# Hybrid decoder block on one core: routing worked out on chip, and a down product of three single-pass products whose weights are split just ahead of the next expert's

## The chip, the core and the metric

The kernel runs on one core of a Trainium2 chip, as one program. The metric is the device time of one execution in microseconds (us). TensorE multiplies, VectorE (DVE), ScalarE (ACT) and GpSimd (POOL) work elementwise, SyncE (SP) issues most of the DMAs; the engines run on their own and wait for each other through semaphores.

## The reference

One decoder layer over 2048 tokens of width 1024. The first half (projections, dilated attention, a state-space branch, a gated merge) is changed only at its end. The second half is a hierarchical mixture of experts: each token picks one of 4 groups, then 2 of the 8 experts in it, and each expert (there are 32) is a gated product of width 512. Cut to what matters:

```
x = x + gt1 * rms_norm(y, g_post_mix)
h = rms_norm(x, g_pre_ffn) * (1 + sc2) + sh2
g_sel = top_k(h @ w_rg + b_rg, 1); top_v, top_i = top_k(e_in, 2)
expert_ids = g_sel * 8 + top_i                       # 2 per token, 4096 assignments
padded = (counts + 127) // 128 * 128                 # every expert's rows in blocks of 128
y_blk = (silu(x_blk @ w1[e]) * (x_blk @ w3[e])) @ w2[e]   # 128x1024 @ 1024x512 twice, @ 512x1024
out[token] += weight * y_blk[row]
x = x + gt2 * rms_norm(out, g_post_ffn)
```

## The kernel before

Stages follow each other with a barrier between: modulation (with tables of the state-space branch), projection, state space, attention, **merge** (`stage_merge`), **route** (`stage_route`), **experts** (`stage_experts`), output. All data is float32. A product can be one float32 product, which TensorE runs as two instructions a tile, or be split by hand: each operand is rounded to the fp32r type by ScalarE ("hi"), the rest is subtracted by VectorE ("lo"), and three fp32r products (hi by hi, lo by hi, hi by lo) are added in PSUM.

**Merge** handles 16 tiles of 128 tokens; step s does the branch products of tile s, the output product of tile s-1 and the router of tile s-2. It stores the normalised rows (`xn`) to memory, and the scale and shift (`acol`, `bcol`) are applied afterwards, by 8 ScalarE instructions a tile (L1551) on the way out of the transposes. SyncE loads the next inputs when `mg` is written (`m_d`).

**Route** picks the experts on VectorE in a chain of small instructions, gets each assignment's place in its expert by two TensorE products with a triangle and with ones, and then GpSimd scatters token numbers into a table in memory by 32 indirect DMAs (L1734), which SyncE reads back (L1744) as `rowtok`: for each block of 128 rows, which tokens it gathers. VectorE meanwhile writes a table `blk` with a row of numbers per block (side of the weight buffer, whether a new expert starts: JOB, counts to wait for).

**Experts** goes over the blocks. Every engine runs the same loop (`pairs`, `body(n)`), its waits taken from `blk`. With the inputs of this case the 32 experts have 49 blocks, rounded up to 50. Of the experts but the last, 19 have one block, 7 have two, 5 have three; the last has one, which with the rounding is followed by one more. The order of blocks per expert, 0 to 31, is 1 1 3 1 1 1 1 1 3 1 2 3 3 2 2 3 1 2 1 2 2 2 1 1 1 1 1 1 1 1 1 1. In `body(n)`:

- TensorE: gate and up products (L2063, 24 fp32r matmuls each, w1 and w3 split), the transposes of the next block's rows (`turn(n+1)`, L2029), the down product of the block before (`down(n-1)`, L2045, 8 float32 products of 128x128 by 128x512, 16 instructions), the transposes of the activations (L2074).
- ScalarE: silu, its half of the scaling of the next rows (L2100) and their hi part (L2105); where JOB is set (the first block of an expert) the hi parts of the **next** expert's w1 and w3, in 4 pieces of 128x2048 (L2117); then the output of block n-1 (L2111).
- VectorE: the product with silu (L2161), the other half of the scaling (L2148), the lo part of the rows (L2145), where JOB is set the 4 lo pieces (L2153), then the copy of the transposed activations (L2169) that the down product reads.
- SyncE: w1, w3 (L1979) and w2 (L1983), 2 MB each, two experts ahead, into two sides; `GpSimd` gathers the rows of the next block.

## Time and profile before

| | us |
|---|---|
| median of 3 runs | 3755.09 |
| range of the runs | 3748.82 to 3768.8 |
| the profiled execution | 3778.58 |
| its span, first to last instruction | 3776.9 |

The profiled execution is 23.5 us slower than the median; its span is 1.7 us shorter than its own time. Over the span TensorE is busy 81%, VectorE 41%, ScalarE 30%, GpSimd 9%. The stages that the change touches stand at 1743 to 2469 (merge), 2469 to 2554 (route), 2554 to 3659 (experts) and 3659 to the end (output). A row of a timeline gives the start, the duration, the engine, the line and the operation, what is written and read, how many instructions were merged in it, and in brackets the engine's idle time before it and what ended it. A TensorE instruction's duration contains its pipeline, so neighbouring ones overlap; its real price is the distance between two starts.

### The profile page before, as it was taken

Reading aid. Unit: us, or ns where it says so; the run is one execution under the profiler, and the core shown is the slowest. Engines: PE = TensorE matmul, PEld = TensorE weight load, DVE = VectorE, ACT = ScalarE, POOL = GpSimd, SP = SyncE. Lnnn points to the kernel's source line nnn. Section 1 sums busy time; section 2 is a strip of 40 time slices with the busy share of each in tenths; the row PEclk is TensorE's granted clock in tenths of the full one; section 3 lists DMA queues with packets and bytes.
Section 4 is the critical chain, followed back from the end, with each engine's and each line's share of the span. In section 5 each row is a group of like instructions: output and inputs, shape, how many; then the busy total and the mean of one; then the engine's idle time right before and its main releaser. Section 6 shows DMA issues by size and latency. Waiting matters only on the chain. (4 is left out here: it accounts for less than half of the span.)

```text
span 3776.9 us, 45665 instructions
## 1 busy us (share of the span) xinstructions
PE 3054.9 (81%) x13436; PEld 2093.3 (55%) x13437; DVE 1564.2 (41%) x3299; ACT 1143.0 (30%) x2241; POOL 355.6 (9%) x455
## 2 busy tenths in 40 slices
PE   4575999899967888886888888804989999998860
PEld 0124888688856555553555555503656666665540
DVE  6814222311114555544544444253454433545536
ACT  1122000211111566542322232203344333434433
POOL 4300111011100000000000000030000000000014
PEclk8787999999988888857889998856999999999985
DMA  6856112411257333335222222039586455767848
GB/s 188 250 200 206 67 70 79 140 67 67 76 189 263 99 95 101 107 93 188 101 79 92 87 95 78 28 12 328 199 304 220 172 183 189 267 231 292 303 150 290
DMA packets 260533, 589.77 MB, mean 156 GB/s; under 512 B 56643, under 2 KB 95555, under 8 KB 253548
## 3 DMA queue, kind: packets, MB, share of 16 engines
q1 hardware_dynamic: 231836, 499.83, 39.2%
q0 software_dynamic: 16816, 56.52, 4.3%
q10 hardware_dynamic: 11808, 32.51, 2.2%
q8 instruction: 38, 0.62, 0.1%
q14 instruction: 35, 0.29, 0.0%
HBM read 459.34 MB, written 142.57 MB: 159 GB/s over the span
## 5 line engine op out<-in xcount | busy, mean ns | idle before, releaser
L783 PE MATMUL pso<-w_in_hi,h_hi 128*128 128x512 f32 x1024 | 405.0, 395 | 20.6 <-issue 14.6
L783 PE MATMUL pso<-w_in_lo,h_hi 128*128 128x512 f32 x1024 | 401.2, 392 | 0.0
L783 PE MATMUL pso<-w_in_hi,h_lo 128*128 128x512 f32 x1024 | 401.1, 392 | 0.0
L2045 PE MATMUL ps_y<-w_sb,actT 128*128 x800 | 357.2, 600 | 8.5 <-DVE actT L2169 8.5
L2153 DVE TENSOR_TENSOR w_lo<-w_lo,w_hi (+1 forms) x128 | 284.7, 2286 | 103.3 <-ACT w_hi L2117 103.3
L2117 ACT ACTIVATE w_hi<-w_lo (+1 forms) x128 | 233.9, 1898 | 172.9 <-DMA w_lo<-in_w_dram 172.9
L2045 PEld LDWEIGHTS ps_y<-w_sb,actT 128*128 128x128 f32 x800 | 149.9, 192 | 180.4 <-issue 180.4
L2063 PE MATMUL ps_g<-w_hi,xgT_hi 128*128 x400 | 171.3, 428 | 83.4 <-DVE w_lo L2153 83.4
L783 PEld LDWEIGHTS pso<-w_in_hi,h_hi 128*128 128x128 f32 x1024 | 194.0, 189 | 63.5 <-issue 17.3
L1106 ACT ACTIVATE probs<-probs,negmax 128x256 f32<-128x256 f32 (+1 forms) x384 | 173.2, 453 | 160.7 <-DVE negmax L1065 160.0
L783 PEld LDWEIGHTS pso<-w_in_lo,h_hi 128*128 128x128 f32 x1024 | 193.7, 189 | 40.9
L783 PEld LDWEIGHTS pso<-w_in_hi,h_lo 128*128 128x128 f32 x1024 | 194.1, 190 | 39.2
L2161 DVE TENSOR_TENSOR act<-act,ps_u 128x512 f32<-128x512 f32 x50 | 34.4, 688 | 345.5 <-PE ps_u L2063 340.5
L826 DVE TENSOR_SCALAR h_exact<-pst,acol,bcol 128x128 f32<-128x128 f32 x256 | 84.5, 402 | 220.3 <-PE pst L776 219.8
L590 PE MATMUL ps_mod_row<-wmod,scol 128*1 128x512 f32 x192 | 104.7, 687 | 85.5 <-DMA wmod<-in_w_mod_dram 85.5
L2063 PE MATMUL ps_g<-w_hi,xgT_lo 128*128 x400 | 165.6, 414 | 0.0
L2063 PE MATMUL ps_g<-w_lo,xgT_hi 128*128 x400 | 164.8, 412 | 0.0
L2063 PE MATMUL ps_u<-w_hi,xgT_hi 128*128 x400 | 158.6, 396 | 0.0
L2063 PE MATMUL ps_u<-w_lo,xgT_hi 128*128 x400 | 158.5, 396 | 0.0
L2063 PE MATMUL ps_u<-w_hi,xgT_lo 128*128 x400 | 158.5, 396 | 0.0
L759 POOL TENSOR_TENSOR h_lo<-h_exact,h_hi 128x1024 fp32r<-128x1024 f32 x32 | 76.6, 2392 | 835.7 <-ACT h_hi L729 835.7
L1430 PE MATMUL psBS<-w_branch_s,sT 128*128 128x512 f32 x256 | 145.4, 732 | 11.0 <-ACT sT L1509 11.0
(352 smaller groups left out, 5134.7 us busy)
## 6 DMA issues: line engine op xcount, KB each, us to landing
w_lo<-in_w_dram SPq DMA_DIRECT2D x64, 2048.0 KB, 15.1
w_sb<-in_w_dram SPq DMA_DIRECT2D x32, 2048.0 KB, 8.5
s_yb<-yo ACTq DMA_DIRECT2D x50, 512.0 KB, 6.3
wmod<-in_w_mod_dram SPq DMA_DIRECT2D x48, 512.0 KB, 5.5
qk<-s_qkvu SPq DMA_DIRECT2D x48, 512.0 KB, 3.8
rec<-s_rec SPq DMA_DIRECT2D x32, 704.0 KB, 4.2
xt<-in_x_dram SPq DMA_DIRECT2D x32, 512.0 KB, 5.3
w_raw<-in_w_in_dram SPq DMA_DIRECT2D x32, 512.0 KB, 5.5
```

The costliest lines, as they stand in the source:

```text
L590: mm = nc.tensor.matmul(psw[0:1, h, :], scol[:, k:k + 1], wm[j % NWB][:, 512 * h:512 * h + 512], start=k == 0, stop=k == KD - 1)
L759: nc.gpsimd.tensor_tensor(hl[b][:, :, :], h[:, :, :], hh[b][:, :, :], ALU.subtract).then_inc(lo_d, 1)
L783: mm = nc.tensor.matmul(pso[n][:, :], a[b][:, k, :], w[:, k, cols], start=k == 0 and m == 0, stop=k == KD - 1 and m == 2)
L826: v.tensor_scalar(h[:, k, :], pst[k // 4][:, k % 4, :], g["acol"][:, 0, k:k + 1], g["bcol"][:, 0, k:k + 1], ALU.mult, ALU.add).then_inc(ht, 1)
L1106: e = nc.scalar.activation(pr[m % 4][:, h, k0:], pr[m % 4][:, h, k0:], ACT.Exp, bias=nm[m % 4][:, h:h + 1], accum_out=osb[r][:, AW + NH + ...
L1430: mm = nc.tensor.matmul(o_[:, h, 0:n], xT_[:, k, :], w_[:, k, 512 * h:512 * h + n], start=k == 0, stop=k == w_.shape[1] - 1)
L2045: mm = nc.tensor.matmul(psY[:, h, :], aT[:, k, :], w2[:, ds(side, 1), k, 512 * h:512 * h + 512].rearrange("p a n -> p (a n)"), start=k == ...
L2063: mm = nc.tensor.matmul(o[:, :], xp[:, k, :], wp[:, ds(side, 1), m, k, :].rearrange("p a n -> p (a n)"), start=k == 0 and q == 0, stop=k = ...
L2117: nc.scalar.activation(piece(hi13, side, j), piece(lo13, side, j).bitcast(F32), ACT.Copy).then_inc(hi_d, 1)
L2153: v.tensor_tensor(piece(lo13, side, j), piece(lo13, side, j).bitcast(F32), piece(hi13, side, j), ALU.subtract).then_inc(lo_d, 1)
L2161: v.tensor_tensor(ac[:, :], ac[:, :], psU[:, :], ALU.mult).then_inc(ac_d, 1)
```

## The change

1. **Route on chip.** The table of rows is made by 32 small float32 products (`at_row` by `in_blk`, 64 columns) that add up in one PSUM bank, and is copied to `rowtok`; the scatters, the table in memory and its read-back are gone. Every expert gets at least one block, so that expert numbers alone say which weights come next. The buffers of w1 and w3 (`expert_buffers`) now exist from this stage on: SyncE loads the first two experts' w1 and w3 at its start, ScalarE and VectorE split the first one, GpSimd gathers block 0. Most rows of `blk` come straight from the block's expert number, which drops seven VectorE instructions over 2048 elements a partition and adds one.
2. **Scale and shift in merge.** `xn` is stored scaled and shifted, by two VectorE instructions over rows (`arow`, `brow`), which 16 float32 products and two copies build at the start of the stage. The 8 small ScalarE instructions a tile become 2 copies of 128x512. In experts the scaling of gathered rows goes: 2 copies and 2 subtractions of 128x512 straight from PSUM.
3. **Down product in three fp32r products** (24 matmuls a block in place of 16 float32 instructions). Activations get a hi part (ScalarE) and a lo part (VectorE). w2 has one raw buffer and one hi and lo each. Its split is in 2 pieces of 128x2048 in the first block of its expert, ahead of the next expert's w1 and w3, and behind `down(n-1)`, which still reads the old parts.
4. **Buffers.** One `xg` and one `yo` instead of two, `mg` gone (merge sums in place, so SyncE's next loads wait for the transposes, `m_tp`), the gate rows `grow` stored to memory at the end of modulation and loaded again where they are used. The 14 stores of zeros move from the start of SyncE's program in experts to its end.

```diff
@@ stage_merge, SyncE and VectorE
-                        sp.wait_ge(m_d, s + 1)
+                        sp.wait_ge(m_tp, 2 * s + 2)
                         load_oyg(s + 2, b)
...
-                    v.tensor_scalar(xn[b][:, :], x1[b][:, :], st["rstd2"][:, 0:1], None, ALU.mult).then_inc(xn_d, 1)
+                    did(v.scalar_tensor_tensor(out=xn[b][:, :], in0=x1[b][:, :], scalar=st["rstd2"][:, 0:1], in1=arow[:, :],
+                                               op0=ALU.mult, op1=ALU.mult), xs_d, t + 1)
+                    v.tensor_tensor(xn[b][:, :], xn[b][:, :], brow[:, :], ALU.add).then_inc(xn_d, 1)
@@ stage_route, TensorE
+                for j in range(2 * NT):
+                    pe.wait_ge(atd, j + 1)
+                    nc.tensor.matmul(ps_r[:, :], at_row[:, j % NA, :], in_blk[:, j // NT, j % NT, :],
+                                     start=j == 0, stop=j == 2 * NT - 1).then_inc(row_mm, 1)
@@ stage_experts, SyncE
+                def rank(r, b):
+                    sp.wait_ge(w2l_d, W2_PIECES * r)
+                    load_w2(r)
+                    start = entry(sp, R_START, r, 1, NBLK)
+                    for m, used in enumerate((g_mm, u_mm)):
+                        sp.wait_ge(used, start)
+                        load_w13(sp, A, E, r + 1, b, m)
@@ TensorE, down
-                            mm = nc.tensor.matmul(psY[:, h, :], aT[:, k, :],
-                                                  w2[:, ds(side, 1), k, 512 * h:512 * h + 512].rearrange("p a n -> p (a n)"),
-                                                  start=k == 0, stop=k == KE - 1)
+                            if h == 0 and k % (KE // W2_PIECES) == 0:
+                                j = k * W2_PIECES // KE
+                                pe.wait_ge(w2l_d, n_split + j if j else n_split)
+                            for q, (a, w) in enumerate(((aTh, w2h), (aTl, w2h), (aTh, w2l))):
+                                mm = nc.tensor.matmul(psY[:, h, :], a[:, k, :], w[:, k, 512 * h:512 * h + 512],
+                                                      start=k == 0 and q == 0, stop=k == KE - 1 and q == 2)
@@ ScalarE, body
                     with act.If(job > 0):
-                        act.wait_ge(w13_in[0], next_a)
-                        act.wait_ge(w13_in[1], next_b)
-                        split_hi(other)
+                        if past(n, 1):
+                            act.wait_ge(y_mm, n)
+                        act.wait_ge(w2_in, w2_n)
+                        split_w2()
+                        for m in ("w1_in", "w3_in"):
+                            act.wait_ge(E[m][0], next_a)
+                            act.wait_ge(E[m][1], next_b)
+                        split_hi(nc, E, other)
                     if past(n, 1):
-                        output(n - 1, i + b - 1, 1 - b)
+                        output(n - 1)
+                    act.wait_ge(a_tp, n + 1)
+                    if past(n, 1):
+                        act.wait_ge(y_mm, n)
+                    nc.scalar.activation(aTh[:, :, :], psA[:, :, :], ACT.Copy).then_inc(ah_d, 1)
@@ VectorE, body
                     with v.If(job > 0):
-                        split_lo(other, n_hi + PIECES - 1)
-                    v.wait_ge(a_tp, n + 1)
-                    if past(n, 1):
-                        v.wait_ge(y_mm, n)
-                    v.tensor_copy(aT[:, :, :], psA[:, :, :]).then_inc(a_T, 1)
+                        split_w2_lo(n_w2)
+                        split_lo(v, E, other, n_hi + PIECES - 1)
+                    v.wait_ge(ah_d, n + 1)
+                    v.tensor_tensor(aTl[:, :, :], psA[:, :, :], aTh[:, :, :], ALU.subtract).then_inc(a_T, 1)
```

ScalarE in the loop of experts, from silu to the transposed activations, before (`w13_hi` is the hi part of w1 and w3, `yo0` the output of the block before):

```order
L2125 ACTIVATE act<-ps_g 128x512
...
L2100 ACTIVATE xgT_exact<-ps_xT0,bcol,acol 128x128 x4
...
L2105 ACTIVATE xgT_hi<-xgT_exact 128x1024
L2127 COMPARE_AND_BRANCH
L2117 ISA
L2117 ACTIVATE w13_hi<-w13_lo 128x2048
...
L2111 ACTIVATE yo0<-ps_y 128x1024
```

and of the change:

```order
L2155 ACTIVATE act<-ps_g 128x512
...
L2134 ACTIVATE xgT_hi<-ps_xT0 128x512
...
L2134 ACTIVATE xgT_hi<-ps_xT1 128x512
L2157 COMPARE_AND_BRANCH
L2146 ACTIVATE w2_hi<-w2_raw 128x2048 x2
L1720 ISA
L1720 ACTIVATE w13_hi<-w13_lo 128x2048
...
L2140 ACTIVATE yo<-ps_y 128x1024
...
L2171 ACTIVATE actT_hi<-ps_aT 128x512
```

Two pieces of w2 now stand between the rows and the first of the four pieces of w1 and w3 (the other three are left out in both).

VectorE at the same place, before:

```order
L2161 TENSOR_TENSOR act<-act,ps_u 128x512
...
L2148 TENSOR_SCALAR xgT_exact<-ps_xT1,acol,bcol 128x128 x4
...
L2145 TENSOR_TENSOR xgT_lo<-xgT_exact,xgT_hi 128x1024
L2164 COMPARE_AND_BRANCH
...
L2153 TENSOR_TENSOR w13_lo<-w13_lo,w13_hi 128x2048
```

and of the change:

```order
L2196 TENSOR_TENSOR act<-act,ps_u 128x512
...
L2183 TENSOR_TENSOR xgT_lo<-ps_xT1,xgT_hi 128x512
L2198 COMPARE_AND_BRANCH
L2188 TENSOR_TENSOR w2_lo<-w2_raw,w2_hi 128x2048
...
L2188 TENSOR_TENSOR w2_lo<-w2_raw,w2_hi 128x2048
...
L1726 TENSOR_TENSOR w13_lo<-w13_lo,w13_hi 128x2048
...
L2202 TENSOR_TENSOR actT_lo<-ps_aT,actT_hi 128x512
```

The lo part of the activations, which the down product needs, stands behind six pieces where the copy stood behind four.

## Rows read from the trace of the kernel before

**Rows 1.** Stretches: start:end, length, busy of PE, PEld, DVE, ACT, POOL, clock, DMA.

```profile
2200.00:2300.00 100.00, 89.18 (x318) 55.32 (x318) 40.49 (x65) 27.56 (x53) 0.00 (x0) 0.91 0.26 95
...
2470.00:2555.00 85.00, 3.75 (x4) 1.18 (x4) 44.73 (x120) 1.75 (x3) 36.65 (x41) 0.52 0.40 1
2555.00:2590.00 35.00, 4.24 (x13) 3.39 (x14) 7.33 (x8) 11.04 (x10) 3.86 (x8) 0.50 0.96 358
2700.00:2800.00 100.00, 86.36 (x323) 59.30 (x322) 49.70 (x44) 46.36 (x45) 5.40 (x12) 0.93 0.82 301
3000.00:3100.00 100.00, 100.00 (x394) 68.83 (x393) 37.57 (x44) 35.23 (x44) 6.75 (x15) 1.00 0.54 190
```

**Rows 2.** Page, groups: count | busy, mean ns of one | idle before, released by.

```profile
L2063 PE MATMUL ps_g<-w_hi,xgT_hi 128*128 x400 | 171.3, 428 | 83.4 <-DVE w_lo L2153 83.4
```

**Rows 3.** Timeline of PE, experts, where it never waits.

```profile
2712.43 1.04 PE L2029 MATMUL ps_xT<-ident,xg 128*128 128x128 f32 x8
2713.31 7.03 PE L2045 MATMUL ps_y<-w_sb,actT 128*128 x16
2720.18 0.60 PE L2074 MATMUL ps_aT<-ident,act 128*128 128x128 f32 x4
2731.86 1.04 PE L2029 MATMUL ps_xT<-ident,xg 128*128 128x128 f32 x8
...
3028.70 0.39 PE L2063 MATMUL ps_u<-w_hi,xgT_lo 128*128 x1
3028.93 0.40 PE L2063 MATMUL ps_u<-w_lo,xgT_hi 128*128 x1
```

**Rows 4.** Timeline of SP, ACT, DVE, PE around a wait at a one-block expert.

```profile
2720.37 0.37 SPq L1983 DMA_DIRECT2D w_sb<-in_w_dram  x1
...
2742.33 7.31 ACT L2117 ACTIVATE w_hi<-w_lo  x4 [6.89 <-DMA w_lo<-in_w_dram]
...
2744.39 8.90 DVE L2153 TENSOR_TENSOR w_lo<-w_lo,w_hi  x4 [7.70 <-ACT w_hi L2117]
...
2746.94 0.79 PE L2063 MATMUL ps_g<-w_hi,xgT_hi 128*128 x1 [6.74 <-DVE w_lo L2153]
...
2760.48 1.04 PE L2029 MATMUL ps_xT<-ident,xg 128*128 128x128 f32 x8
```

**Rows 5.** Timeline of PE around a short wait of the down product.

```profile
2931.86 8.82 PE L2045 MATMUL ps_y<-w_sb,actT 128*128 x16 [2.00 <-DVE actT L2169]
```

**Rows 6.** Timeline from the router to the first product; last, the end chain's start.

```profile
2465.59 3.63 PE L1470 MATMUL psBS<-w_router,x2T 128*128 128x36 f32 x16 [2.15 <-ACT x2T L1551]
...
2480.48 0.69 DVE L1774 TENSOR_TENSOR r_OHs<-r_OH 128x512 f32<-128x512 f32 x1
...
2543.56 0.97 POOL L1734 DMA_INDIRECT s_row_tok<-r_tok,dest  x1 [0.30 <-issue]
...
2587.73 0.79 PE L2063 MATMUL ps_g<-w_hi,xgT_hi 128*128 x1 [25.84 <-DVE w_lo L2153]
...
3659.15 0.97 POOL yr L2215
```

**Rows 7.** Timeline of merge: its first VectorE row, then two steps'; DMA issues there.

```profile
1747.76 0.17 DVE L1579 TENSOR_TENSOR mx_all<-o_in 128x8 f32<-128x8 f32 x1 [13.69 <-DMA o_in<-s_o]
...
2216.03 0.75 DVE L1635 TENSOR_SCALAR xn<-x,st_rstd 128x1024 f32<-128x1024 f32 x1
...
2258.05 0.75 DVE L1635 TENSOR_SCALAR xn<-x,st_rstd 128x1024 f32<-128x1024 f32 x1
...
2262.34 2.91 ACT L1551 ACTIVATE x2T<-psT,bcol,acol 128x128 f32<-128x128 f32 x8 [2.28 <-PE psT L1423]
...
o_in<-s_o SPq DMA_DIRECT2D x33, 264.0 KB, 3.0
```

**Rows 8.** Timeline of PE and SP at the end of modulation.

```profile
280.58 2.08 PE L610 MATMUL ps_mod_row<-ident,gcol 128*128 128x128 f32 x8 [3.63 <-DVE gcol L634]
...
279.93 22.37 SPq L188 DMA_DIRECT2D s_rec<-s_kpad  x16
```

More of the change, by code:

```diff
@@ L1714, in stage_route @@
-        zd = c.sem("r_zero")
-        rows = S["row_tok"]
+        OH = sb("OH", [P, 2, NGR, EPG, NT])
+        oh, upto, before = (sb(n, [P, NE, NT]) for n in ("oh", "upto", "before"))
+        rank = sb("rank", [P, NE, NT])
+        nb, first, st0 = (sb(n, [P, NE]) for n in ("nb", "first", "st0"))
+        cum = sb("cum", [P, P])
+        cum_c = sb("cum_c", [P, 1])
+        ended = sb("ended", [P, NBLK])
+        be, hf = sb("be", [P, NBLK]), sb("hf", [P, NBLK])
+        tab = sb("tab", [P, META + 1, NBLK])
@@ new lines, in _ @@
+                v.tensor_scalar(ended[:, :], iq[:, 0:NBLK], cum_c[:, 0:1], None, ALU.is_ge).then_inc(endd, 1)
+                for k in range(2):
+                    tt(both[k], both[k], rank[:, :, :], ALU.mult)
+                    did(v.tensor_reduce(dest_f[:, k, :], both[k].rearrange("p e t -> p t e"), AX_X, ALU.add))
+                floor(dblk[:, :, :], dest_f[:, :, :], 1.0 / P, -0.5 + 0.5 / P)
+                did(v.scalar_tensor_tensor(out=doff[:, :, :], in0=dblk[:, :, :], scalar=-float(P), in1=dest_f[:, :, :],
+                                           op0=ALU.mult, op1=ALU.add))
```

490 lines of the change are left out of this document (241 added, 249 removed).

## The prediction

> **What bounds the kernel now.** I read the busy shares first, then the stretches, then who waits for whom in each stage. The shares say little, since the stages have different limits. Between 3000 and 3100 us TensorE is busy throughout at the full clock (granted clock 1.00, the 2.4 GHz level): there the expert stage is bound by TensorE. Between 2700 and 2800 us it is busy 86%, at 301 GB/s of DMA. Before the experts lie 85 us (2470 to 2555) in which TensorE does almost nothing, and 35 us in which the DMA engines work at 0.96 of their time and TensorE still waits [rows 1].
>
> In the expert stage all waits of the gate product are for the lo part of w1 and w3: 83.4 us in 9 waits [rows 2], of which 25.84 are the very first [rows 6]. 400 matmuls of 8 a block make 50 blocks. The last wait is therefore, in this order, routing, then TensorE's own work, and at one-block experts the arrival and split of the next weights. VectorE and ScalarE are busy half their time, but only because their work for a new expert comes in a burst: 7.31 us on ScalarE and 8.90 on VectorE [rows 4]. Whether such a burst is free depends on where in the block it starts, and this is what the change moves.
>
> **A block of experts.** Starts of neighbouring fp32r matmuls are 0.233 us apart [rows 3]. Gate and up are 48 of them: 11.2 us. From the transposes of rows (2712.43) to the down product is 0.88, the float32 down product takes 6.87 (2713.31 to 2720.18), and the next block's transposes of rows start at 2731.86, so a block takes 19.43 us [rows 3], of which 0.48 are the transposes of the activations. In the changed kernel the down product is 24 x 0.233 = 5.6. An undisturbed block then takes 18.15: 1.26 less, or 63 us over 50 blocks if nothing else waits.
>
> **The split ahead.** In an expert's first block ScalarE now waits for `down(n-1)`, then does 2 pieces of w2 and 4 of w1 and w3; VectorE follows. Count from the start of the gate product, t. `down(n-1)` ends at t + 11.2 + 0.88 + 5.6 = 17.7. ScalarE starts about 0.25 later (nearest step: 2.06 us lie between ScalarE's first piece and VectorE's, of which 1.83, a quarter of 7.31, are the piece). VectorE starts at 17.95 + 2.06 = 20.0 and takes 8.90 / 4 = 2.225 a piece. Two pieces of w2 end at 24.45, then comes the first of w1; the gate product follows 2.55 behind VectorE's start (2744.39 to 2746.94 [rows 4]). So the next gate product, if it belongs to the next expert, starts at t + 27.0. TensorE's own work ended at 18.15: it waits 8.85 us. Before, the burst started without waiting for the down product, and its first piece was ready near the end of it.
>
> In an expert with more blocks the next gate product needs nothing new, but `down(n)` needs the lo part of the activations, which stands on VectorE behind all six pieces: 20.0 + 6 x 2.225 = 33.35, plus 0.7 for itself and 0.15 of signal, 34.2. TensorE arrives there at 18.15 + 12.1 = 30.2, and waits 4.0.
>
> **The clock after a wait.** After the 6.74 us wait the gate and up products take 2746.94 to 2760.48, 13.54 us in place of 11.2: 2.3 more [rows 4]. Even a 2.00 us wait makes the down product 8.82 in place of 7.03, 1.8 more [rows 5]. I take 2.4 after 8.85 and 2.0 after 4.0; the bounds are none (a wait may fall luckily) and 3 and 2.5. *TensorE: Matmul & The Clock Gate* of the Trainium skill (section "Why this matters for your kernels") asks for no gaps between bursts of matmuls, as the array then falls to the slow level: by that rule this change, which shortens the work and lengthens the gap, gives time back. The rows above agree.
>
> **Sum of the expert stage**, from the first gate product to the first instruction of output. The 19 one-block experts ahead of the last: 18 x 29.4 = 529, and the first of all, which has no down product ahead of it (t + 11.2 + 0.9 + 1.2 for the rows, then the same 2.06 + 4.45 + 2.55, and 2.4 of clock), 25. Seven of two blocks: 2 x 18.15 + 4.0 + 2.0 = 42.3 each, 296. Five of three: 60.5 each, 302. The last two blocks up to the second's end 42.3, the final down product with its wait, copy and store 18 (5.6 + 2 clock + 1.3 + 6 + barrier): 60. Together 1212. Before it is 3659.15 - 2587.73 = 1071.4 [rows 6]. **+141 us.** With no clock price it would be +70, with the high one +160.
>
> Are the weights there in time? w2 of an expert and w1, w3 of the next are issued when the split of w2 before is done, 2.5 us before t. Before, the three together took from 2720.37 to 2742.33, 22.0 us [rows 4]. ScalarE asks for w2 at 17.95 and w1, w3 at 21.6, that is 20.4 and 24.1 us after the issue: 2 us to spare. The single `xg` and `yo` have a block's time each and cost nothing. The zero stores, now last, lie beside the last blocks.
>
> **Route.** The one-hot sum ends at 2481.2 [rows 6]; more POOL fills ahead move it by about 1.6. Then on VectorE: a scan (nearest row, 0.69 for 512 elements; taken 1.7), six operations over 512 elements at 0.69, one over 2048 at 2.29, some 15 small ones at 0.2, and 1.5 of waits for the rank product: 12.5, to 2495.3. The 32 products: the router's 8 take 3.63 us at the low clock [rows 6], 0.45 each, so 14.5, to 2509.8. After it the rest of the table (20 x 0.22), the gates (1.5) and the lo pieces of expert 0 (8.9), 2525 with a copy. With a barrier of 1.5 and the transposes and split of block 0 (4.5) the first gate product starts at 2531. It was 2587.73: **-56 us**. Bounds: the products at 0.25 each instead (-62), or at twice 0.45 and a slow scan (-38).
>
> **Merge.** Per tile the 8 small ScalarE instructions (2.91 us) become two that end after 1.15: the router product, which waits for them, comes 1.7 earlier. `xn` costs 1.28 + 1.22 in place of 0.75, 1.75 later at 2260.6, still ahead of ScalarE's 2262.34 [rows 7]. For 14 tiles -24; for the last two the longer `xn` cancels it. SyncE's loads now wait for `m_tp`, about 24 us later in a step of 42.0 (2216.03 to 2258.05); they land 3.0 us after issue [rows 7], before `combine` needs them by my count, with 2 to 5 us in hand against TensorE. At the start `combine` waits for the two rows: 16 products at 2.08 us per 4 [rows 8] and two copies of 1.25 give 11.5 us from 1743, so 1754 in place of 1747.76 [rows 7]: +7. Together **-17**, bounds -30 and +20.
>
> **Modulation and output.** SyncE's last work is the stores up to 302 us [rows 8]; the 1 MB store of the gate rows behind them and its landing add 4 us. In output the load of 512 KB is covered by the first gathers. **+4.**
>
> **Sum:** 141 - 56 - 17 + 4 = +72. On the profiled execution's 3778.6 that is 3851; on the median of 3755.1, **3827 us**.
>
> **Rivals.**
> - *The clock is not lost in experts* (waits of the same length, full speed behind them): -70, 3757, no change. Against it: every wait of 2 us and more that I looked at was followed by slow matmuls [rows 4, 5].
> - *The clock is granted throughout, merge too*: at a mean grant of 0.91 between the levels 0.5 and 1.0, merge runs 18% of each 42 us step at the low clock [rows 1, 7], 7.6 us, worth 3.8 a tile. If the shorter gap in front of the router product frees it, and experts keep theirs, another -60: 3698, faster. It decides from the point where a gap of 8.85 us leaves the next matmuls 0.233 apart, which no row shows.
> - *The weights come late*: if the three transfers take 25 us and not 22, each of 19 one-block experts waits 3 us more: +57, 3884. For it: only 2 us in hand. Against it: a one-block expert's 7.3 MB (three times 2.1, rows in, rows out) in 29.4 us is 250 GB/s, below the 301 of now [rows 1]. *DMA: Bandwidth & Descriptors* of the Trainium skill (section "Bandwidth") puts the memory side at about 358 GB/s a core; the trace has exactly 358 in the stretch at 2555 [rows 1], so 7.3 MB can't take under 20.5 us, which lies below my 27 and leaves this rival to latency alone.
> - *Merge's late loads stall `combine`*: 3 us a tile and the 24 not gained: +66, 3893.
> - *Route is not shortened*: the 32 products with their row building go one after the other through two engines at over 1 us each (a matmul, a signal and a VectorE instruction): +20 on the sum, 3847 to 3860.
>
> **Chances.** Forecast 0.62 (own range 3795 to 3860), clock in experts 0.07, clock throughout 0.04, late weights 0.10, merge 0.06, route 0.07, rest 0.04. The range takes in the high side up to late weights and the low side down to most of the clock rival: 3765 to 3885. A measurement of this kernel can tell about 0.5%, 19 us, from no change. Faster than 3736: 0.06. Within 19 us: 0.10. Slower: 0.84.
>
> **What would show it.** TensorE idle before the gate product of an expert that follows a one-block one near 8.9 us, released by VectorE's lo piece; idle of about 4 us before the down product, released by `actT_lo`; starts of one-block experts 29 us apart, where a pair took 19.43 and 28.62 before, 24.0 on average [rows 3, 4]. ScalarE's first piece of w2 right behind the down product, not behind a DMA (else the weights are late). First gate product near 2520 of the new trace (2531 less merge, plus modulation). Steps of merge 40.3 apart. I am wrong if the split of w2 starts before the down product ends, or if the gaps leave the clock alone.

## The result and the profile after

The kernel before took 3764.31 us (median of 8 runs, 3748.82 to 3773.25), the changed one 3781.27 (8 runs, 3769.62 to 3798.16). The ratio is 1.0055, 95% interval 1.0029 to 1.0080: **slower by 0.3 to 0.8%**, 11 to 30 us. The forecast was +72 us, a time of 3827. The median moved the way that was forecast, but by 17 us, which is less than the 19 us that the prediction named as indistinguishable from no change. The stages show which term of the sum was off.

I cut both profiled executions at the same five events: first matmul of merge, last addition of logits, first gate product, first gather of the output, end.

| stage | before | after | difference | forecast |
|---|---|---|---|---|
| ahead of merge | 1748.5 | 1732.3 | -16.2 | +4 (with output) |
| merge | 720.8 | 648.9 | **-71.9** | **-17** |
| route | 118.5 | 61.7 | -56.7 | -56 |
| experts | 1071.4 | 1204.8 | +133.3 | +141 |
| output | 117.8 | 120.4 | +2.6 | (see above) |
| span | 3776.9 | 3768.0 | -8.9 | +72 |

The first line is not the change's. In fourteen further profiled executions, thirteen of them of variants that have the changed kernel's code there, this part took 1733 to 1758 us, without any order by kernel; before_2copies, which has the code of before there, took 1733. Without it the four stages give +7, the timed runs +17 to +21 in the middle; the remaining 10 us are of the size by which single executions differ. The profiled execution of after is the fastest of its eight.

Experts first. The windows of one step of a one-block expert, of merge, and of the whole stage of experts (start:end, length, busy us of PE, PEld, DVE, ACT, POOL, then granted clock, DMA share, GB/s):

```profile
2583.76:2613.21 29.45, 20.96 (x85) 16.81 (x85) 15.88 (x11) 14.11 (x12) 1.35 (x3) 0.79 0.70 248
1880.00:2080.00 200.00, 182.13 (x696) 112.81 (x695) 106.44 (x163) 55.35 (x95) 0.00 (x0) 1.00 0.27 93
2443.00:3648.00 1205.00, 978.33 (x4200) 789.22 (x4200) 554.99 (x392) 511.78 (x444) 92.88 (x152) 0.90 0.59 209
```

TensorE's work in the experts shrank, from 998 us to 978, and its waits grew. The gate product's own row in the page, which answers to [rows 2], and the row of TensorE's waits for the down product:

```profile
L2105 PE MATMUL ps_g<-w_hi,xgT_hi 128*128 x400 | 182.7, 457 | 164.4 <-DVE w_lo L1726 161.6
```

```profile
PE ps_y L2088 <- DVE actT_lo L2202: 56.3, 14, 12.2
```

161.6 us in 19 waits where 83.4 stood in 9, and 56.3 us in 14 waits (most of them 3.4 us) where the down product of before waited 8.5 us in 5. The timeline of one such step, PE, then ACT, DVE and SP, answers to [rows 4]:

```profile
2583.76 0.79 PE L2105 MATMUL ps_g<-w_hi,xgT_hi 128*128 x1 [8.48 <-DVE w_lo L1726]
2597.78 1.03 PE L2071 MATMUL ps_xT<-ident,xg 128*128 128x128 f32 x8
...
2604.12 0.60 PE L2116 MATMUL ps_aT<-ident,act 128*128 128x128 f32 x4
2613.21 0.79 PE L2105 MATMUL ps_g<-w_hi,xgT_hi 128*128 x1 [8.48 <-DVE w_lo L1726]
...
2604.32 3.71 ACT L2146 ACTIVATE w_hi<-w_raw 128x2048 fp32r<-128x2048 f32 x2 [4.82 <-PE ps_y L2088]
2607.94 7.29 ACT L1720 ACTIVATE w_hi<-w_lo  x4
...
2606.26 4.49 DVE L2188 TENSOR_TENSOR w_lo<-w_raw,w_hi 128x2048 fp32r<-128x2048 f32 x2 [5.93 <-ACT w_hi L2146]
2610.67 8.89 DVE L1726 TENSOR_TENSOR w_lo<-w_lo,w_hi  x4
...
2581.34 0.37 SPq L2027 DMA_DIRECT2D w_raw<-in_w_dram  x1
2582.74 2.41 SPq L1732 DMA_DIRECT2D w_lo<-in_w_dram  x2
```

ScalarE starts on w2 right when the down product ends and is held by it, not by a DMA (w2 had been issued 23 us earlier); the gate product starts 2.54 us behind the first lo piece's start at 2610.67, and TensorE has waited 8.48. From the gate product to the transposes of rows it takes 14.02 us, where 11.2 are undisturbed. This is the forecast picture, row by row.

In merge, the steps are 37.6 us apart and the clock is 1.00. Before, the inner steps were 43.0 apart on average (42.0 in the pair of [rows 7]). One step's passage of light work on TensorE, before:

```profile
2219.87 1.04 PE L1423 MATMUL psT<-ident,xn 128*128 128x128 f32 x8
2223.47 1.98 PE L1470 MATMUL psBS<-w_router,x2T 128*128 128x36 f32 x16 [2.56 <-ACT x2T L1551]
...
2229.12 9.03 PE L1430 MATMUL psBS<-w_branch_s,sT 128*128 128x512 f32 x16 [0.69 <-ACT sT L1509]
```

and after:

```profile
2081.81 1.04 PE L1433 MATMUL psT<-ident,xn 128*128 128x128 f32 x8
2083.59 1.98 PE L1488 MATMUL psBS<-w_router,x2T 128*128 128x36 f32 x16 [0.74 <-ACT x2T L1568]
...
2088.78 7.13 PE L1440 MATMUL psBS<-w_branch_s,sT 128*128 128x512 f32 x16 [0.69 <-ACT sT L1528]
```

The wait before the router product fell by 1.82 us, as forecast (1.7). But the branch product behind it, the same 16 matmuls, fell too, from 9.03 to 7.13, and from the start of the router product to the start of the branch product it is 5.19 us where it was 5.65.

In route, the end of the logits, the 32 rows and the lo pieces of expert 0 on VectorE, then the products of the rows and the first gate product on TensorE, answer to [rows 6]:

```profile
2381.17 0.19 DVE L1629 TENSOR_TENSOR logits<-psBS,b_router 128x36 f32<-128x36 f32 x1 [6.38 <-PE psBS L1488]
...
2406.85 11.35 DVE L1930 TENSOR_SCALAR r_at_row<-r_iq,r_doff,r_tok 128x128 f32<-128x128 f32 x32
...
2427.79 8.89 DVE L1726 TENSOR_TENSOR w_lo<-w_lo,w_hi 128x2048 fp32r<-128x2048 f32 x4
...
2407.33 13.89 PE L1840 MATMUL ps_rows<-r_in_blk,r_at_row 128*128 128x64 f32 x64 [6.53 <-DVE r_at_row L1930]
...
2442.89 0.79 PE L2105 MATMUL ps_g<-w_hi,xgT_hi 128*128 x1 [1.51 <-DVE xgT_lo L2183]
```

### The profile page after: what moved, and what is told of

Same layout as the page of the kernel before. It is cut to its first block and busy times, and to the rows that moved or that the text cites. A ratio compares the mean times of both kernels' runs of the same rounds, so it can differ in the third digit from the quotient of the medians.

```text
span 3768.0 us, 46060 instructions
## 1 busy us (share of the span) xinstructions
PE 2983.4 (79%) x13938; PEld 2185.0 (58%) x13939; DVE 1666.2 (44%) x3224; ACT 1190.5 (32%) x2110; POOL 346.1 (9%) x427
## 5 line engine op out<-in xcount | busy, mean ns | idle before, releaser
L2105 PE MATMUL ps_g<-w_hi,xgT_hi 128*128 x400 | 182.7, 457 | 164.4 <-DVE w_lo L1726 161.6
L1726 DVE TENSOR_TENSOR w_lo<-w_lo,w_hi (+1 forms) x132 | 293.4, 2284 | 10.3 <-ACT w_hi L1720 10.3
L2188 DVE TENSOR_TENSOR w_lo<-w_raw,w_hi 128x2048 fp32r<-128x2048 f32 x64 | 143.8, 2289 | 185.3 <-ACT w_hi L2146 185.3
L2088 PE MATMUL ps_y<-w_hi,actT_hi 128*128 128x512 f32 x400 | 170.7, 427 | 56.3 <-DVE actT_lo L2202 56.3
L2105 PEld LDWEIGHTS ps_g<-w_hi,xgT_hi 128*128 128x128 f32 x400 | 86.8, 217 | 189.2 <-issue 169.5
L2105 PE MATMUL ps_g<-w_hi,xgT_lo 128*128 x400 | 175.8, 440 | 0.0
L2146 ACT ACTIVATE w_hi<-w_raw 128x2048 fp32r<-128x2048 f32 x64 | 118.9, 1905 | 149.8 <-PE ps_y L2088 149.8
L2088 PE MATMUL ps_y<-w_lo,actT_hi 128*128 128x512 f32 x400 | 165.5, 414 | 0.0
L2088 PE MATMUL ps_y<-w_hi,actT_lo 128*128 128x512 f32 x400 | 165.2, 413 | 0.0
L735 ACT ACTIVATE h_hi<-h_exact 128x1024 fp32r<-128x1024 f32 x32 | 33.9, 1060 | 400.4 <-DVE h_exact L832 400.4
```

Source lines behind the costliest of these rows:

```text
L735: nc.scalar.activation(hh[b][:, :, :], h[:, :, :], ACT.Copy).then_inc(hi_d, 1)
L1726: v.tensor_tensor(w13_piece(E["lo13"], side, j), w13_piece(E["lo13"], side, j).bitcast(F32), w13_piece(E["hi13"], side, j), ALU.subtract). ...
L2088: mm = nc.tensor.matmul(psY[:, h, :], a[:, k, :], w[:, k, 512 * h:512 * h + 512], start=k == 0 and q == 0, stop=k == KE - 1 and q == 2)
L2105: mm = nc.tensor.matmul(o[:, :], xp[:, k, :], wp[:, ds(side, 1), m, k, :].rearrange("p a n -> p (a n)"), start=k == 0 and q == 0, stop=k = ...
L2146: nc.scalar.activation(w2_piece(w2h, j), w2_piece(w2r, j), ACT.Copy).then_inc(w2h_d, 1)
L2188: v.tensor_tensor(w2_piece(w2l, j), w2_piece(w2r, j), w2_piece(w2h, j), ALU.subtract).then_inc(w2l_d, 1)
```

## The experiments

Stages of the profiled execution in us, median of the timed runs and ratio to the kernel before on the same chip. The kernel before had medians of 3754.7 to 3770.1 from chip to chip, so rows are compared by their ratios, and differences of medians hold to some 10 us. All that is not named is as in the changed kernel.

| kernel | merge | experts | median | ratio, 95% interval |
|---|---|---|---|---|
| before | 720.8 | 1071.4 | 3764.3 | |
| changed | 648.9 | 1204.8 | 3781.3 | 1.0055, 1.0029 to 1.0080 |
| swap_both | 649.0 | 966.9 | 3550.5 | 0.9455, 0.9434 to 0.9476 |
| swap_engines | 648.8 | 1293.7 | 3869.1 | 1.0303, 1.0273 to 1.0334 |
| swap_loads | 654.9 | 1204.6 | 3786.0 | 1.0051, 1.0031 to 1.0072 |
| f32down | 654.8 | 1080.8 | 3667.3 | 0.9756, 0.9734 to 0.9778 |
| f32down_loads | 653.2 | 1007.8 | 3585.8 | 0.9527, 0.9498 to 0.9556 |
| swap_both_again | 653.2 | 968.3 | 3554.4 | 0.9452, 0.9434 to 0.9471 |
| swap_tail | 648.6 | 934.5 | 3506.8 | 0.9334, 0.9312 to 0.9357 |
| gap_warm | 648.6 | 1211.5 | 3793.0 | 1.0103, 1.0065 to 1.0141 |
| merge8 | 672.6 | 1206.8 | 3805.5 | 1.0123, 1.0100 to 1.0146 |
| merge16 | 691.1 | 1206.7 | 3818.4 | 1.0178, 1.0134 to 1.0221 |
| merge16_warm | 671.4 | 1206.0 | 3808.7 | 1.0153, 1.0109 to 1.0197 |
| merge8_warm | 674.5 | 1201.8 | 3819.5 | 1.0152, 1.0096 to 1.0209 |
| merge2_warm | 657.4 | 1206.1 | 3784.1 | one run |
| before_2copies | 646.7 | (other routing) | 3644.7 | not comparable |

### Experts: is it the order or the work?

The theory: the split of w2 is no burden in itself; the loss comes from w1 and w3 standing behind it, and it behind the down product. The rival: six pieces per expert are too much for the two engines in any order.

**swap_both** turns the order on all three engines.

```diff
@@ SyncE, rank
-                    sp.wait_ge(w2l_d, W2_PIECES * r)
-                    load_w2(r)
                     start = entry(sp, R_START, r, 1, NBLK)
                     for m, used in enumerate((g_mm, u_mm)):
                         sp.wait_ge(used, start)
                         load_w13(sp, A, E, r + 1, b, m)
+                    sp.wait_ge(w2l_d, W2_PIECES * r)
+                    load_w2(r)
@@ ScalarE, body (VectorE likewise)
                     with act.If(job > 0):
-                        if past(n, 1):
-                            act.wait_ge(y_mm, n)
-                        act.wait_ge(w2_in, w2_n)
-                        split_w2()
                         for m in ("w1_in", "w3_in"):
                             act.wait_ge(E[m][0], next_a)
                             act.wait_ge(E[m][1], next_b)
                         split_hi(nc, E, other)
+                        if past(n, 1):
+                            act.wait_ge(y_mm, n)
+                        act.wait_ge(w2_in, w2_n)
+                        split_w2()
```

> The changed kernel, but in an expert's first block the next expert's w1 and w3 are split ahead of the expert's own w2 (ScalarE, VectorE), and SyncE loads them ahead of w2. Theory 1 (the experts' +133 us come from the order: w1 and w3 stand behind a wait for the down product): the idle of 8.5 us before each gate product that follows a one-block expert and the wait for actT_lo go; one-block experts come down to what the transfers allow, 22.0 us for the three of before or a little more, 24; a block in an expert of several takes 18.15. Experts stage (first gate product to first load of output): 18 x 24 + 25 + 7 x 36.3 + 5 x 54.5 + 54 = 1037 us in place of 1204.8, total about 3615. Rival (the split of w2 itself is what VectorE and the clock can't carry, in any order): one-block experts stay at 27 or more, experts over 1090, total over 3665.

Measured: 3550.48, 5.5% faster than before, experts 966.9. The gate product's row in the page of swap_both, then ScalarE in one of its one-block experts and the gate product that follows:

```profile
L2105 PE MATMUL ps_g<-w_hi,xgT_hi 128*128 x400 | 164.4, 411 | 14.3 <-DVE w_lo L1726 12.8
```

```profile
3236.10 7.32 ACT L1720 ACTIVATE w_hi<-w_lo  x4 [0.18 <-issue]
3243.49 3.73 ACT L2146 ACTIVATE w_hi<-w_raw 128x2048 fp32r<-128x2048 f32 x2
...
3260.36 0.49 PE L2105 MATMUL ps_g<-w_hi,xgT_hi 128*128 x1 [1.34 <-DVE w_lo L1726]
```

161.6 us of waits have become 12.8. Blocks stand 18.05 us apart wherever TensorE does not wait (18.15 in the forecast's count), and no one-block expert takes more than 20.2, far under the 24 that I took from the kernel before as the price of the transfers. The work is the same, so the order is the cause; the rival is out.

**swap_engines** leaves SyncE's order as it is in the changed kernel. Its diff is the second half of the one above.

> As the run before it, but SyncE keeps the order of the changed kernel: w2 of the expert ahead of w1 and w3 of the next, which so wait for the split of the w2 before. Theory 1: waits for w1 and w3 on ScalarE take the place of the wait for the down product; one-block experts about 27 us, experts stage about 1090, total about 3666. Rival (the order of the transfers doesn't matter, only that on the engines): as swap_both within 10 us.

Measured: 3869.05, experts 1293.7. Both expectations missed. ScalarE and TensorE at a one-block expert:

```profile
2670.24 5.51 ACT L1720 ACTIVATE w_hi<-w_lo  x3 [16.75 <-DMA w_lo<-in_w_dram]
```

```profile
2674.85 0.79 PE L2105 MATMUL ps_g<-w_hi,xgT_hi 128*128 x1 [16.14 <-DVE w_lo L1726]
```

SyncE holds w1 and w3 until the w2 before is split (`w2l_d`), and that split now stands behind w1 and w3 themselves. A loop has closed: load, split of w1 and w3, split of w2, next load, about 36 us a round. I had counted the load's delay but not that the condition for it had moved too.

**swap_loads** has the first half of the diff alone.

> The changed kernel, but only SyncE's order is turned: the next expert's w1 and w3 are loaded ahead of the expert's w2, while the engines still split w2 first. If the order on the engines is the cause of the 8.5 us (theory 1), it stays: the w2 that ScalarE then waits for is issued behind w1 and w3 but had 20 us, so the idle stays 8.5 or grows by what w2 comes later; experts 1204.8 to 1260, total 3781 to 3837. Rival (the order of the loads alone would do): experts near the 966.9 of swap_both, total 3545.

Measured: 3786.02, experts 1204.6, the waits again 8.48 and 8.49. SyncE's order alone changes nothing, the engines' order alone makes it worse, both together take 238 us off the experts. In the changed kernel the limit is the split, and in swap_engines the load.

**f32down** puts the float32 down product back, with its two-sided w2 (`w2_sb`) and its loads, and keeps the rest of the change.

```diff
-                            for q, (a, w) in enumerate(((aTh, w2h), (aTl, w2h), (aTh, w2l))):
-                                mm = nc.tensor.matmul(psY[:, h, :], a[:, k, :], w[:, k, 512 * h:512 * h + 512],
-                                                      start=k == 0 and q == 0, stop=k == KE - 1 and q == 2)
+                            mm = nc.tensor.matmul(psY[:, h, :], aT[:, k, :],
+                                                  w2[:, ds(side, 1), k, 512 * h:512 * h + 512].rearrange("p a n -> p (a n)"),
+                                                  start=k == 0, stop=k == KE - 1)
```

> The changed kernel with the float32 down product and the two-sided w2 of before; routing on chip, the rows of gains, the new merge stay. Theory (the +133 us of the experts hang on the split of w2 alone): experts stage back to 1071 less the first wait of 25.84 that routing now hides, about 1046 to 1071; total 3781 - 134 to 3781 - 159, 3622 to 3647. Rival (part of the loss comes from the single xg and yo or from the affine moved to merge): experts stage over 1085.

Measured: 3667.32, experts 1080.8: 20 us over the top of what I expected for the time, 10 over that for the stage. The first wait of 25.84, which made the lower bounds, lies ahead of the first gate product and so in route, not in experts. It does not explain the upper bounds, from which it was not taken off: 10 us are the stage itself, 6 are merge, where this execution lost the clock in two steps, and the rest stays open. Against 1071.4 of before the stage is nearly as it was: the single `xg` and `yo` and the move of scale and shift cost 9 us at most, taken together. So 124 of the +133 us hang on the down product in three parts and the split of w2 that it needs.

The steps of one-block experts still go 26.5 and 21.8 in turn. ScalarE and SyncE there:

```profile
2621.43 7.31 ACT L1720 ACTIVATE w_hi<-w_lo  x4 [8.78 <-DMA w_lo<-in_w_dram]
```

```profile
2599.44 0.37 SPq L2022 DMA_DIRECT2D w_sb<-in_w_dram  x1
2600.72 3.62 SPq L1732 DMA_DIRECT2D w_lo<-in_w_dram  x2
```

ScalarE waits for the w1 and w3 that were issued at 2600.72, 1.3 us behind a load of w2. Their buffer was last read by the block that began at 2580.19, w1 by 2585.8 and w3 by 2591.4 (5.6 us a product), so it had been free for 15 and 9 us: the loads stood in SyncE's queue behind a wait for a down product. The kernel before does the same. **f32down_loads** moves that wait behind them.

```diff
+                def late_w2(r, b):
+                    sp.wait_ge(y_mm, entry(sp, R_START, r - 1, 1, NBLK))
+                    load_w2(r, b)
                 def rank(r, b, w2_too=True):
                     start = entry(sp, R_START, r, 1, NBLK)
                     for m, used in enumerate((g_mm, u_mm)):
                         sp.wait_ge(used, start)
                         load_w13(sp, A, E, r + 1, b, m)
-                    sp.wait_ge(y_mm, start)
-                    load_w2(r + 1, b)
+                    if w2_too:
+                        late_w2(r, 1 - b)
```

> f32down (3667 us, experts 1080.8) with SyncE's queue in another order: w2 of an expert, whose load waits for a down product, is no longer ahead of the next expert's w1 and w3 but behind them. In f32down two one-block experts take 19.4 + 28.9 (steps 26.5, 21.8 in turn, 24.2 on average) and ScalarE waits 8.78 us for w1 and w3, which SyncE issued behind that wait. If the queue behind the wait is what holds f32down (and the kernel before), and not the 305 GB/s: one-block experts near 19.6, experts 50 x 19.42 plus start and end 35, about 1010, total about 3597. Rival (the memory gives no more): experts stay at 1075 to 1085, total 3667.

Measured: 3585.84, 81 us less than f32down for the position of one wait; experts 1007.8 (expected 1010); all blocks 19.42 apart but the first two (19.56, 21.84) and the last (20.24). A window of 115 us over one-block experts, first f32down_loads, then swap_both, and 96 us of the kernel before:

```profile
3222.00:3337.00 115.00, 115.00 (x449) 78.69 (x448) 58.95 (x43) 50.65 (x43) 7.71 (x16) 1.00 1.02 376
```

```profile
3222.00:3337.00 115.00, 109.69 (x504) 88.77 (x504) 94.55 (x61) 84.15 (x67) 8.13 (x18) 1.00 1.03 383
```

```profile
3487.00:3583.00 96.00, 82.44 (x304) 56.41 (x304) 51.11 (x45) 45.34 (x45) 5.41 (x12) 0.93 0.84 305
```

305 GB/s was no limit of the memory; 376 and 383 are reached as soon as the queue lets them.

**swap_both_again**, beside it on the same chip:

> swap_both once more, on the same chip as f32down_loads: its ratio to the kernel before was 0.9455. If the shorter down product is worth 1.37 us a block (19.42 against 18.05) and nothing else lies between the two, it is 50 x 1.37 = 69 us less f32down_loads' lead in nothing: total 60 to 75 us under f32down_loads, about 3550 on the median of before of 3755.

Measured: 3554.39, the same ratio as before, but only 31 us under f32down_loads (experts 39 less), where 60 to 75 were expected. Some 12 us of what is missing lie in one-block experts, 18.4 to 20.8 apart; the DMA share there is 1.03, so the transfers are the likely limit, which no run tests. Some 18 us stand at the end. TensorE and then SyncE in swap_both:

```profile
3399.50 0.80 PE L2088 MATMUL ps_y<-w_hi,actT_hi 128*128 128x512 f32 x1 [31.81 <-DVE actT_lo L2202]
```

```profile
3353.78 22.63 SPq L2049 DMA_DIRECT2D s_yb<-zero_rows  x12
3377.89 1.63 SPq L2053 DMA_DIRECT2D w_lo<-in_w_dram  x2
```

SyncE first issues fourteen zero stores in 27.6 us (the row shows twelve of them), then the two small loads that release the last split. The changed kernel has the same queue, and waits 12.25 us there. **swap_tail** turns it.

```diff
+                sp.wait_ge(u_mm, entry(sp, R_START, NE - 1, 1, NBLK))
+                for m, name in enumerate(("w1", "w3")):
+                    sp.dma_start(lo13[:, 0, m, 0, :].bitcast(F32), A[name][0, NE - 1, 0:P, :]).then_inc(E[("w1_in", "w3_in")[m]][0], 16)
                 sp.wait_ge(w2l_d, W2_PIECES * (NE - 1))
                 load_w2(NE - 1)
                 sp.wait_ge(zero_d, 1)
...
-                sp.wait_ge(u_mm, entry(sp, R_START, NE - 1, 1, NBLK))
-                for m, name in enumerate(("w1", "w3")):
-                    sp.dma_start(lo13[:, 0, m, 0, :].bitcast(F32), A[name][0, NE - 1, 0:P, :]).then_inc(E[("w1_in", "w3_in")[m]][0], 16)
```

> swap_both with SyncE's tail in another order: the small last loads of w1 and w3, which release the last split, stand ahead of the last w2 and of the zero stores. In swap_both TensorE waits 31.81 us for actT_lo at the last block but one (12.25 in the changed kernel), while SyncE issues 12 zero stores in 22.63 us and only then the loads for which ScalarE waits 32.56. If that queue is the cause: the wait falls to under 2 us, the rest stays, experts 967 to 937, total about 3523. Rival (the loads arrive late for another reason): wait over 15, total over 3537.

Measured: 3506.84, experts 934.5, the wait of 31.81 gone. This is the fastest version: 6.7% under the kernel before.

### Experts: the price of the clock

**gap_warm** fills the 8.5 us after a one-block expert with matmuls that nobody reads.

```diff
+WARM = 28
...
+                    with pe.If(job > 0):
+                        for _ in range(WARM):
+                            nc.tensor.matmul(psD[:, :], g["ident"][:, :], g["ident"][:, :], start=True, stop=True)
```

> The changed kernel with 28 extra matmuls of the identity (float32, 128x128, 0.28 us each, 7.8 us) into a free PSUM bank at the end of the first block of each expert, where after a one-block expert TensorE waits 8.5 us. If the idle is what costs the clock behind it: the gate and up products of a new expert take 11.2 us in place of 13.5, 19 x 2.3 = 44 us less; in the 12 experts of several blocks the extra matmuls stand 7.8 us long ahead of the second block, of which the wait for actT_lo gives back 4 and its clock 2: +22. Experts 1204.8 to about 1183, total about 3760. Rival (the clock behind the wait falls for another reason): gate and up stay at 13.5, experts +46, total 3827.

```profile
2641.02 1.03 PE L2073 MATMUL ps_xT<-ident,xg 128*128 128x128 f32 x8
2647.80 6.42 PE L2123 MATMUL ps_d<-ident 128*128 128x128 f32 x56
2656.44 0.49 PE L2108 MATMUL ps_g<-w_hi,xgT_hi 128*128 x1 [2.23 <-DVE w_lo L1727]
```

The wait left is 2.23, and of the steps of one-block experts most are 26.8 us, four 28.2 or 28.3, in place of 28.5 and 29.45. The granted clock goes with it: 1.00 over the products of a step of 26.8, 0.88 over the products of a step of 28.2, where the changed kernel has 0.79 and 0.86. So 1.7 to 2.7 us of a step were the clock, as forecast (2.4). In experts of several blocks the extra matmuls cost more than I had counted, and the stage is 7 us longer, not 22 shorter: the two blocks of a two-block expert with no wait ahead take 44.3 us where they took 41.4 to 42.3. The mechanism is borne out by the steps; the size expected for the whole is a miss.

### Merge: which part gave 72 us?

**before_2copies** is the kernel before with one edit.

```diff
-                            for k in range(4):
-                                kk = 4 * h + k
-                                e = nc.scalar.activation(xT[:, kk, :], psT[h][:, k, :], ACT.Identity,
-                                                         bias=g["bcol"][:, 1, kk:kk + 1], scale=g["acol"][:, 1, kk:kk + 1])
-                            e.then_inc(x_T, 1)
+                            nc.scalar.activation(xT[:, 4 * h:4 * h + 4, :], psT[h][:, :, :], ACT.Copy).then_inc(x_T, 1)
```

> The kernel before, but the router's rows leave PSUM in 2 large ScalarE copies; the scale and shift of the router's rows are left out (so the routing is another, and only merge can be read, not the total). The buffer mg, the early loads and the short xn of before stay. Clock theory: the 8 small instructions alone held the merge back; step 42.0 goes to 37.6 to 38.0, clock 0.91 to 1.00, merge 720.8 to about 655. Rival (mg that is gone or the later loads of the change gave part of the gain): step stays over 39.5.

Measured: merge 646.7, 74 us less than before, with `mg`, the early loads and the short `xn` of before in place. The kernel leaves out scale and shift of the router's rows, so only merge can be read. Its window over eight steps:

```profile
1883.30:2219.30 336.00, 305.54 (x1181) 190.68 (x1180) 167.76 (x270) 87.48 (x153) 0.00 (x0) 1.00 0.27 96
```

The whole gain of merge, and its clock, come from the router's rows leaving PSUM in two instructions. 1.8 us a tile is the shorter wait; the rest, (74 - 14 x 1.8) / 16 = 3.0 us a tile, goes with the clock, an estimate by difference.

**merge8** takes eight small copies in the changed kernel, `ACT.Copy` of 128 columns each.

> The changed kernel, but the router's rows leave PSUM in 8 small ScalarE copies as before, not in 2 large ones. The step of merge was 42.0 us before and is 37.6. Theory 2 (the wait before the router product, 2.6 us a tile before and 0.74 now, is what let the granted clock fall to 0.91; with it short the clock stays at 1.00): the wait is back at 2.5, the clock falls to about 0.9, the step goes back to 41 to 42 us, +60 us in all, total 3841. Rival A (the gain is only the chain, 1.7 us a step, and the rest comes from elsewhere, as mg that is gone or the later loads): step 39.3, +27, total 3808, clock still 1.00. Rival B (other parts of the change alone): step 37.6.

Measured: 3805.48, merge 672.6, +24. Steps of two kinds, in one execution of one code:

```profile
1955.00:1996.00 41.00, 37.17 (x134) 22.52 (x134) 20.58 (x32) 10.21 (x23) 0.00 (x0) 0.92 0.27 90
2076.00:2114.00 38.00, 34.32 (x136) 21.51 (x135) 20.50 (x32) 10.21 (x23) 0.00 (x0) 1.00 0.28 97
```

The wait is 1.12 us in both; the branch product takes 9.73 us in the one and 7.13 in the other. The eight copies keep ScalarE busy for 1.47 us a tile, the two large ones for 1.08, the eight `Identity` with scale and shift of before for 2.91 [rows 7]. Neither expectation holds whole: the clock is lost in some steps only.

**merge16**: sixteen copies of 64 columns.

> The changed kernel, but the router's rows leave PSUM in 16 small ScalarE copies (64 columns each) and not in 2. In the changed kernel TensorE waits 0.74 us before the router product and the granted clock of merge's steps is 1.00; with 8 copies it waited 1.15, and the steps were of two kinds, 40.9 us at a clock of 0.94 and 38.0 at nearly 1.00. Clock theory: the wait grows to about 2.8 (as before, 2.56), the clock falls in every step, the step is 37.6 + 2.1 + 2.9 = 42.6 us, merge (649 us) grows by 70, total 3851. Chain alone: step 39.7, clock 1.00, +29, total 3811.

Measured: 3818.39, merge 691.1 (expected 719 or 678), steps 38.9 to 43.4, clock 0.92. The wait grew only to 1.63, since 64 columns cost less than I took. Between the two expectations again, and on the side of the clock: 0.9 us more of wait than in the changed kernel, and 3.0 us more a step.

**merge16_warm**, **merge8_warm** and **merge2_warm** put matmuls of the identity into the wait: 8, 4 and 5 of them.

```diff
                         turn(1, xn[b][:, 512:1024], x_tp)
+                        for _ in range(WARM):
+                            nc.tensor.matmul(psS[:, 1, 0:P], g["ident"][:, :], g["ident"][:, :], start=True, stop=True)
                         pe.wait_ge(x_T, 2 * (s - 1))
```

> As merge16, with 8 extra matmuls of the identity (float32, 128x128, about 0.28 us each, 2.2 us together) ahead of the wait for the router's rows, into the place that the router product then overwrites. The chain is as long as in merge16. Clock theory: TensorE is no longer idle there, the granted clock stays at 1.00, the step is 39.7 us and not 42.6, merge about 680, total about 3812. Rival (the idle before the router product has nothing to do with the clock; it falls by something else in the step): as merge16 or some us slower.

Measured: 3808.70, merge 671.4, clock 0.98, the wait gone, steps of 38.4 and 40.2 in turn. Merge is better by 20 us than in merge16, as a theory of idle time wants, but not whole; this is one profiled execution of each, and the medians lie 10 us apart.

> merge8 with 4 extra matmuls of the identity (float32, 128x128, 0.23 us each, 0.9 us) ahead of the wait for the router's rows, which was 1.15 us there. The chain of work is that of merge8. Clock theory: the steps of 40.9 us are gone, all are 38.0, clock 1.00, merge 672.6 to about 656. Rival (the two kinds of step have another cause): some steps stay at 40.9.

Measured: merge 674.5, against 672.6 without the fill. The rival's case: steps of 40.9 stay, here behind a wait of 0.23:

```profile
2232.63 1.98 PE L1491 MATMUL psBS<-w_router,x2T 128*128 128x36 f32 x16 [0.23 <-ACT x2T L1572]
...
2238.24 9.69 PE L1441 MATMUL psBS<-w_branch_s,sT 128*128 128x512 f32 x16 [0.69 <-ACT sT L1531]
```

> The changed kernel (2 copies, TensorE idle 0.74 us before the router product, steps 37.6 us at clock 1.00) with 5 extra matmuls of the identity (float32, 128x128) there, 1.2 us: the idle is gone, and the passage of light work from the transposes of xn to the branch product is about 0.4 us longer, as long as in merge8 and merge8_warm (7.35 us), where some steps took 40.9. If the length of the passage decides and not the idle in it: some steps go to 40 to 41 us. If the idle decides: all steps stay at 37.6 to 38.0 and the clock at 1.00.

Measured (one execution): merge 657.4, no idle before the router product, and three steps of 40.5 or 40.6 among nine of 37.6 to 37.8. Taking the idle away did not guard the clock. In four of the nine profiled executions whose merge is the changed kernel's own, it took 653 to 655 us instead of 649, with one or two steps of 40.4 to 41.5. So the changed kernel itself stands at the edge: the passage of transposes, router product and short waits, from the transposes of `xn` to the branch product, is 6.97 us there and the clock falls behind it rarely; in merge2_warm it is 7.08, and the clock falls in a quarter of the steps; in merge8 and merge8_warm 7.35, in half; in merge16 7.86, in ten of fourteen; in the kernel before 8.8 or more, in thirteen of fourteen. Length alone does not settle it either: merge16_warm has 7.86 too, and there the clock falls in every other step. Which property of the passage the clock answers to stays open; that it is not the one wait alone is shown.

## Why the prediction was right in part

The time of 3781 lies below the forecast's own range of 3795 to 3860. That the total came out near no change was given 0.10.

**Experts, +141: right** (+133.3). The mechanism held: ScalarE behind the down product, wait of 8.85 (8.82 at the first, then 8.48 to 8.53), step of 29.4 (28.5 and 29.45 in turn, 29.0), about 2.4 us of clock. The second block of an expert of several took 23.3 us as a rule where 18.15 + 6.0 was forecast. That the sum is off by only 8 us is in part luck. The 18 one-block experts behind the first took 510 us, not 529: five of them follow an expert of several blocks, have no wait ahead of them and took 26.8 each. The last two blocks and the end took 72 us, not 60. swap_both shows that this is the order's doing: 238 us lie between the two orders.

**Route, -56: right** (-56.7). The 32 products took 13.89 us (14.5), their rows on VectorE ran beside them at 0.35 each (11.35 for 32), and the first gate product began 61.7 after the last logits.

**Modulation and output, +4:** output +2.6; the store of the rows can't be told from the scatter of the first stages.

**Merge, -17: the step that failed** (-71.9). The parts that it counted hold: the router's rows leave 1.7 us earlier (1.82), the start is longer by 5.6 us where 7 was forecast (10.2 us from the first load's issue to the first VectorE row, against 4.6), the later loads stall nothing. The clock was put at nothing in this term. Those 1.7 us lie in the passage behind which the clock is lost, so TensorE's work behind the wait got shorter too, the branch product above all: 3.0 us a tile by the sum of before_2copies, which gives the whole difference with this one edit. [rows 5] had the sign: there a wait of 2.00 us behind transposes was followed by a down product 1.8 us longer, and merge's wait was 2.56. I had the price too: the rival on the clock priced it at 3.8 us a tile from the mean grant of 0.91. But I tied it to the clock in the experts and gave the pair 0.04, on the ground that a gap of 8.85 us would not go unpunished. These are two places with two answers. In one execution the clock fell behind waits of 8.5 us and was kept behind the shorter passage. Merge's term should have stood at -17 with a bound near -78, by itself.

**The late weights** did not come late: ScalarE waits for w1 and w3 once, 11.0 us, at the very end. There lies a smaller miss, the zero stores "beside the last blocks": TensorE waits 12.25 us at the last down product but one where 4.0 were counted, and swap_tail shows that this queue can hold 32 us. It is most of the 12 us by which the end was longer.

**The bound of the memory** was misread, without harm to the sum. The 22.0 us for three transfers in [rows 4] are their duration, but a step need not be that long. The kernel before left the DMA engines nearly idle until SyncE could issue them (last columns: clock, DMA share, GB/s):

```profile
2711.00:2720.00 9.00, 9.00 (x31) 4.95 (x30) 5.30 (x7) 6.55 (x8) 1.35 (x3) 1.00 0.20 58
2720.00:2742.00 22.00, 20.20 (x81) 13.66 (x79) 10.75 (x11) 7.30 (x9) 1.35 (x3) 1.00 0.95 340
```

In swap_both the three take as long (issued from 3213.46 to 3215.52, used at 3236.10), but w2 of the next set is issued at 3233.00, before they are used, and no step is longer than 20.2 us. And I quoted 358 GB/s from *DMA: Bandwidth & Descriptors* of the Trainium skill (section "Bandwidth") as what a core can't exceed. That section does call it the limit of a core on the memory side. It also gives it as what each core of a pair gets when both stream, and 425 GB/s for one alone on a large transfer. This kernel runs on one core, and the windows show 376 and 383: the measurement is above 358.

## What to carry to other kernels

When two splits feed one engine, the one that is wanted first goes first, and the loads, their release and the splits have to be turned together: one of them alone gave nothing here, or 88 us more, both together 231 less (medians; 93 and 226 by the ratios). A load in a queue waits for all that the queue waits for, so set a condition that comes late behind the loads that are already free to go; that gave 81 us without touching an engine's work, and 44 more at the tail. And where a row's granted clock lies under 1.00 in a stage, price what it would give back if the change shortens that stage's passages of light work, separately for every stage.

## What the hardware showed that I had not expected

- One core drew 383 GB/s over 115 us, with weights, gathers and stores mixed.
- Merge's steps are of two kinds within one execution of one code, 38.0 and 40.9 us, with the same waits to 0.01 us; the difference lies in the clock granted behind the same passage.
- Small float32 matmuls of the identity held the clock in most experts' gaps (28, which the trace counts as 56, in 6.42 us), but not in merge, where 4 or 5 of them stood between transposes and a product 36 columns wide (657.4 us against 648.9, 674.5 against 672.6); 8 of them gave back part (671.4 against 691.1).
- ScalarE's `Identity` with per-partition scale and shift is dearer than its `Copy`: eight of 128x128 out of PSUM keep it busy for 2.91 us, eight copies of the same tiles for 1.47, two of 128x512 for 1.08.
